# First attention's queries and keys: transposes on TensorE replaced by 32x32 turns on VectorE and an exchange through HBM

## The chip, the cores and the metric

The kernel runs on one core of a Trainium2 chip. Five engines work side by side, each with its own list of instructions: TensorE (PE, matrix products; PEld is its loading of the stationary operand), VectorE (DVE), ScalarE (ACT), GpSimd (POOL), and SyncE (SP), which here only issues DMAs. They meet through semaphores. A DMA that SP issues is spread over 16 DMA engines, and its semaphore tells when the bytes have landed. The metric is the device time of one execution in microseconds, before: 926.08, the median of three (924.59 to 926.23).

## The reference

Two decoder layers over 256 positions of width 1024, in float32. Each layer is `x += 1/2 SwiGLU`, `x += attention`, `x += 1/2 SwiGLU`, every part behind an RMSNorm. The change lies in the first layer's attention:

```python
q, k, v = jnp.split(u @ w_qkv, [D_MODEL, 2 * D_MODEL], axis=-1)
q = apply_partial_rope(q.reshape(B, S, DIFF_HEADS, 2, DIFF_SUB_DIM), cos, sin)
k = apply_partial_rope(k.reshape(B, S, DIFF_HEADS, 2, DIFF_SUB_DIM), cos, sin)
s = jnp.einsum('bqhcd,bkhcd->bhcqk', q_blk, k).astype(f32) * scale      # 8 heads, 2 parts of 64
a = p[:, :, 0] - lam * p[:, :, 1]
```

The rotation needs positions on the partitions and turns the first 16 of every 64 columns. The scores contract over the 64 columns of a head's part, so both operands must then lie with those columns on the partitions: q and k have to be transposed in between.

## The kernel before

The 256 positions are two blocks of 128 (`pos` 0 and 1). A weight matrix is taken in units of 128 x 2048 numbers (1 MB, two DMAs of 512 KB), of which four are held (`UNITS_HELD`, `slot(u)`). SP loads unit u into `raw` once VectorE has split unit u-4 (semaphore `s_lo`). ScalarE makes its high part `w_hi` (L1359) when TensorE has used the unit that lay there before, VectorE the low part `w_lo` (L1742), and TensorE multiplies each 128 x 512 piece three times (high by high, high by low, low by high; L513). `columns_pass` is such a pass over half a unit column: 12 products.

The order is written out by hand on every engine. In the stage of the change TensorE runs, for `part` 0 (q), 1 (k), 2 (v) and each pos, four passes `i` = 0 to 3; half j of the 1024 columns is ready after i = 2j+1. ScalarE copies a finished bank to SBUF scaled by the norm (`projection`, L1498), GpSimd rotates that half in place (`rope`, L1281 to L1290, then `s_rope`). TensorE transposes it in four 128x128 squares per half against the identity (`qk_transposes`, L574; the name `ident,att` is these, since q_a and k_a lie in the buffer att). ScalarE copies the result from PSUM into `qT` and `kT_a` (`qk_transposed`). `qk_ready(pos)` lets TensorE go on when these copies are done, and the scores follow (L737 puts the mask into the bank, L744 multiplies): heads 0 to 7 of pos 0 behind pass (2, 0, 1), the first round of pos 1 behind pass (2, 1, 1). Other work of TensorE is put between, so that it need not wait.

The transpose by way of HBM is already in use for other data: the residual x before most norms (`x_moved`, L1035 and L1047) and the inner FFN activations (`h_out`, `h_in`, L1006 and L1014). VectorE turns every 32x32 square of a 128x512 half (STREAM_TRANSPOSE), SP writes the 256 KB to HBM (out), waits for that to land, and reads it back with four DMAs of 64 KB (in, `H_READS`) that put the squares into their transposed places.

SP works its list strictly in order: a wait in it holds up every load behind it. Around the change the list is: `x_moved`, units 4 to 11 of w_qkv (`columns`), four units of w_o (`rows(U_WO_A, 4, ...)`), then the next FFN.

Of the kernel before, what the change touches and what calls it, by code (L numbers as in the profile page):

```python
# [38 lines left out]
P = 128  # L39
D = 1024  # L40
# [85 lines left out]
def trunk(nc, a, out):  # L126
    with ExitStack() as ctx:
# [87 lines left out]
        x_landed = [[xn[:, pos, BANK * j:BANK * (j + 1)] for j in range(2)] for pos in range(NPOS)]  # L215
        last_turned = [h[:, pos, CH:2 * CH] for pos in range(NPOS)]
# [4 lines left out]
        kT_a = [f[:, 4 * D:5 * D].rearrange("p (k s) -> p k s", k=HEADS // 2) for f in (att_1, att_2)]  # L221
# [49 lines left out]
        s_land_hi = [sem(f"s_land_hi{i}") for i in range(NPOS)]  # L271
        s_y = sem("s_y")
# [197 lines left out]
        def _(pe):  # L470
# [255 lines left out]
            def scores(layer, pos, r):  # L726
# [12 lines left out]
                for i in range(n):  # L739
                    head = n * r + i  # L740
                    for c, b in enumerate(pair(r)):
                        rows = slice(HD * c, HD * (c + 1))
                        kT = kT_a[head // 4][rows, head % 4, 0:keys] if layer == 0 else kT_b[rows, head // 4, 0:keys]
                        mm = nc.tensor.matmul(bank[b][:, keys * i:keys * (i + 1)], qT[rows, head, own(pos)], kT,  # L744
# [163 lines left out]
            def qk_transposes(which, pos):  # L908

                for j in range(2):  # L910
                    pe.wait_ge(s_rope, rotated(("q_a", "k_a")[which], pos, j))
                    transposes(tiles((q_a, k_a)[which][:, pos, :], j), qk_bank(which, pos, j),
                               ("qkT", which, pos, j))

            def qk_ready(pos):
                for which in range(2):
                    for j in range(2):
                        in_sbuf(pe, ("qkT", which, pos, j))


            for part in range(3):
                u0 = U_QKV + 4 * part
                for pos in range(NPOS):
                    for i in range(4):
# [20 lines left out]
                        if (pos, i) == (0, 2):  # L945
                            qk_transposes(1, 1)
# [47 lines left out]
        def _(sp):  # L994
# [135 lines left out]

            def columns(u0, n_chunks, w, name):
# [1118 lines left out]
```

## Time and profile before

| | |
|---|---|
| times of three executions | 924.59, 926.08, 926.23 us; median 926.08 |
| profiled execution, first to last instruction | 923.1 us; no time of its own is given beside the span, and the median is 3.0 us above the span |
| PE busy / PEld busy | 99% / 81% of the span |
| DVE, ACT, POOL busy | 62%, 51%, 10% |
| chain that ended last | PE 95%, DVE 2%, issue 1%, ACT 1%, DMA 1% |
| DMA | 200.75 MB, 217 GB/s over the span |

In the rows, L followed by a number is a line of the kernel; `bank` is PSUM, `raw` the landed weights. A matmul's record lasts longer than its slot since matmuls are pipelined: the distance of two starts is what one costs. SPq rows are the issue of a DMA by SP; the landing comes later and has its own number.

### The profile page before, as it was taken

Reading aid. Unit: us, or ns where it says so; the run is one execution under the profiler, and the core shown is the slowest. Engines: PE = TensorE matmul, PEld = TensorE weight load, DVE = VectorE, ACT = ScalarE, POOL = GpSimd, SP = SyncE. Lnnn points to the kernel's source line nnn. Section 1 sums busy time; section 2 is a strip of 40 time slices with the busy share of each in tenths; the row PEclk is TensorE's granted clock in tenths of the full one; section 3 lists DMA queues with packets and bytes.
Section 4 is the critical chain, followed back from the end, with each engine's and each line's share of the span. In section 5 each row is a group of like instructions: output and inputs, shape, how many; then the busy total and the mean of one; then the engine's idle time right before and its main releaser. Section 6 shows DMA issues by size and latency. Waiting matters only on the chain.

```text
span 923.1 us, 11582 instructions
## 1 busy us (share of the span) xinstructions
PE 913.7 (99%) x4235; PEld 749.6 (81%) x4235; DVE 568.9 (62%) x616; ACT 471.4 (51%) x638; POOL 94.8 (10%) x172
## 2 busy tenths in 40 slices
PE   9999999999999999999999999999999999999997
PEld 7888888878878888888888888888876778888885
DVE  5656663674587756665468566654578775656542
ACT  6544543465686645444445545433468664444431
POOL 1100006534311100000002000000030010000000
PEclk9999999999999999999999999999999999999999
DMA  9798677656522788876557788874672288888621
GB/s 307 247 300 250 228 254 229 214 193 230 184 92 92 221 264 269 248 256 225 184 177 242 235 250 249 305 244 167 198 274 93 92 278 257 264 248 287 223 83 45
DMA packets 166877, 200.75 MB, mean 217 GB/s; under 512 B 14840, under 2 KB 136768, under 8 KB 166832
## 3 DMA queue, kind: packets, MB, share of 16 engines
q1 hardware_dynamic: 165872, 199.27, 66.5%
q0 software_dynamic: 512, 0.36, 0.5%
q8 instruction: 27, 0.44, 0.2%
q10 hardware_dynamic: 448, 0.53, 0.2%
q14 instruction: 18, 0.15, 0.0%
HBM read 183.34 MB, written 16.78 MB: 217 GB/s over the span
## 4 chain that ended last, share of the span: by engine, by line
PE 95%; DVE 2%; issue 1%; ACT 1%; DMA 1%; SPq 0%; POOL 0%; POOLq 0%; ACTq 0%
PE bank L513 59%; PE bank L552 19%; PE bank L558 9%; PE bank L574 2%; PE bank L744 1%; PE bank L617 1%; DVE w_lo L1742 1%; PE bank L797 1%; PE bank L719 1%; PE bank L775 1%; DMA x<-in_x 1%; PE bank L737 1%; DVE xT_lo L1774 0%; ACT w_hi L1359 0%; DVE x L1789 0%
## 5 line engine op out<-in xcount | busy, mean ns | idle before, releaser
L1742 DVE TENSOR_TENSOR w_lo<-raw,w_hi 128x2048 fp32r<-128x2048 f32 x153 | 349.5, 2292 | 193.8 <-ACT w_hi L1359 193.5
L1359 ACT ACTIVATE w_hi<-raw 128x2048 fp32r<-128x2048 f32 x154 | 294.7, 1917 | 194.5 <-PE bank L558 100.0
L513 PE MATMUL bank<-w_hi,xT_hi 128*128 128x512 f32 x816 | 319.4, 391 | 0.9 <-DVE w_lo L1742 0.9
L513 PE MATMUL bank<-w_lo,xT_hi 128*128 128x512 f32 x816 | 317.6, 389 | 0.0
L513 PE MATMUL bank<-w_hi,xT_lo 128*128 128x512 f32 x816 | 307.9, 389 | 0.0
L513 PEld LDWEIGHTS bank<-w_hi,xT_hi 128*128 128x128 f32 x816 | 153.2, 188 | 34.1 <-DVE w_lo L1742 2.3
L513 PEld LDWEIGHTS bank<-w_hi,xT_lo 128*128 128x128 f32 x816 | 153.2, 188 | 32.2
L513 PEld LDWEIGHTS bank<-w_lo,xT_hi 128*128 128x128 f32 x816 | 153.2, 188 | 31.4
L552 PE MATMUL bank<-w_hi,hT_hi 128*128 128x512 f32 x348 | 135.6, 390 | 0.0
L552 PE MATMUL bank<-w_lo,hT_hi 128*128 128x512 f32 x348 | 135.4, 389 | 0.0
L558 PE MATMUL bank<-w_hi,hT_lo 128*128 128x512 f32 x348 | 107.2, 389 | 0.0
L1414 ACT ACTIVATE hT_hi<-xn 128x512 f32 (+1 forms) x40 | 25.0, 625 | 108.6 <-DMA xn<-h_bounce 108.6
L558 PEld LDWEIGHTS bank<-w_hi,hT_lo 128*128 128x128 f32 x348 | 65.3, 188 | 13.6
L552 PEld LDWEIGHTS bank<-w_lo,hT_hi 128*128 128x128 f32 x348 | 65.3, 188 | 13.5
L552 PEld LDWEIGHTS bank<-w_hi,hT_hi 128*128 128x128 f32 x348 | 65.3, 188 | 13.5
L1193 POOL TENSOR_SCALAR ms<-ss 128x1 f32<-128x1 f32 x13 | 10.8, 831 | 594.7 <-ACT junk L1378 594.6
L1851 DVE TENSOR_TENSOR hT_lo<-xn,hT_hi 128x512 f32 (+1 forms) x40 | 27.5, 688 | 55.2 <-ACT hT_hi L1414 55.0
L1835 DVE SCALAR_TENSOR_TENSOR h<-bank,rstd,silu 128x256 f32<-128x256 f32 x88 | 41.6, 477 | 28.2 <-ACT silu L1408 28.2
L1408 ACT ACTIVATE silu<-bank,rstd 128x256 f32<-128x256 f32 x88 | 40.1, 462 | 32.1 <-PE bank L513 32.1
L1378 ACT ACTIVATE junk<-x 128x1024 bf16<-128x1024 f32 x13 | 13.7, 1055 | 44.4 <-DVE x L1789 23.0
L1843 DVE STREAM_TRANSPOSE silu<-h 128x512 f32<-128x512 f32 x40 | 28.5, 712 | 1.4
L552 PE MATMUL bank<-w_hi,xT_hi 128*128 128x512 f32 x64 | 26.3, 411 | 0.1
(182 smaller groups left out, 601.5 us busy)
## 6 DMA issues: line engine op xcount, KB each, us to landing
raw<-in_ffn_w_down SPq DMA_DIRECT2D x88, 512.0 KB, 5.1
raw<-in_ffn_w_gate SPq DMA_DIRECT2D x86, 512.0 KB, 5.9
raw<-in_ffn_w_up SPq DMA_DIRECT2D x86, 512.0 KB, 7.2
raw<-in_a_w_qkv SPq DMA_DIRECT2D x24, 512.0 KB, 5.4
h_bounce<-silu SPq DMA_DIRECT2D x40, 256.0 KB, 6.5
xn<-h_bounce SPq DMA_DIRECT2D x160, 64.0 KB, 3.4
xn<-x_bounce SPq DMA_DIRECT2D x64, 64.0 KB, 2.0
raw<-in_a_w_o SPq DMA_DIRECT2D x8, 512.0 KB, 5.2
```

The costliest lines, as they stand in the source:

```text
L513: mm = nc.tensor.matmul(bank[b][:, :], xs[:, kt, own(pos)], ws[:, slot(u), cols], start=(kt == 0 and i == 0), stop=(kt == KT - 1 and i == 2))
L552: nc.tensor.matmul(bank[acc(pos, j)][:, :], lhs_hi[:, kt, own(pos)], ws[:, slot(u), cols], start=(kt == 0 and i == 0), stop=False)
L558: mm = nc.tensor.matmul(bank[acc(pos, j)][:, :], lhs_lo[:, kt, own(pos)], w_hi[:, slot(u), cols], start=False, stop=(kt == n_kt - 1))
L574: mm = nc.tensor.transpose(bank[b][:, P * i:P * (i + 1)], src, ident[:, :])
L1359: nc.scalar.activation(w_parts(u)[0], raw[:, slot(u), :], ACT.Copy).then_inc(s_hi, 1)
L1378: nc.scalar.activation(junk[:, :], x[:, pos, :], ACT.Square, accum_out=ss[:, pos:pos + 1]).then_inc(s_ss, 1)
L1408: nc.scalar.activation(silu_of(pos, j, g), bank[acc(pos, j)][:, 0:CH], ACT.Silu, scale=rstd[:, pos:pos + 1]).then_inc(s_silu, 1)
L1414: nc.scalar.activation(hT_hi[:, bass.ds((g + turn) * 4, 4), own(pos)].rearrange("p t (q s) -> p t q s", q=4), landed[pos].rearrange("p (q ...
L1742: nc.vector.tensor_tensor(lo, raw[:, slot(u), :], hi.bitcast(F32), ALU.subtract).then_inc(s_lo, 1)
L1835: nc.vector.scalar_tensor_tensor(out=h[:, pos, CH * j:CH * (j + 1)], in0=bank[b][:, CH:2 * CH], scalar=rstd[:, pos:pos + 1], in1=silu_of(p ...
L1843: nc.vector.transpose(turned[pos].rearrange("p (q t s) -> p t q s", q=4, t=4), h[:, pos, :].rearrange("p (t q s) -> p t q s", t=4, q=4)).t ...
L1851: nc.vector.tensor_tensor(hT_lo[:, tile, own(pos)].rearrange("p t (q s) -> p t q s", q=4), landed[pos].rearrange("p (q t s) -> p t q s", q ...
```

## The change

TensorE's 32 transposes of q and k and ScalarE's eight copies of them are gone. In their place, for each of q and k, each pos and each half j: VectorE turns the 32x32 squares of the rotated half into `xn` (`qk_turn`), SP writes it to HBM (`qk_out`, 256 KB) and reads it back with four DMAs of 64 KB (`qk_in`) into `qk_landed`, at the place of the former qT and kT_a. `qk_ready` waits for these landings. A landed half holds four heads; for q the positions of the four are interleaved one by one (`"p (s t) -> p t s"`, t = 4), for k in runs of 32 (`"p (a t s) -> p t a s"`), and the score product reads them so.

```diff
-        def qk_bank(which, pos, j):
-
-            return acc(1, j) if (which, pos) == (1, 1) else 4 + 2 * (pos if which == 0 else 0) + j
+        def qk_tile(which, pos, head, c):
+
+            wide = qk_landed[which][head // 4][HD * c:HD * (c + 1), :]
+            if which == 0:
+                return wide.rearrange("p (s t) -> p t s", t=4)[:, head % 4, own(pos)]
+            return wide.rearrange("p (a t s) -> p t a s", t=4, s=P // 4)[:, head % 4, 0:4 * pos + 4, :]
...
             def qk_ready(pos):
-                for which in range(2):
-                    for j in range(2):
-                        in_sbuf(pe, ("qkT", which, pos, j))
+                pe.wait_ge(s_qk_landed[pos], 2 * 2 * H_READS * 16)
...
-                        if (part, pos, i) == (1, 0, 3):
-                            qk_transposes(0, 0)
-                        if (part, pos, i) == (1, 1, 0):
-                            qk_transposes(0, 1)
...
-                        if (pos, i) == (0, 0):
-                            qk_transposes(1, 0)
...
-                        if (pos, i) == (0, 2):
-                            qk_transposes(1, 1)
...
+            def qk_out(which, pos, j):
+
+                sp.wait_ge(s_qk_turned, half_no(pos, j) + 2 * NPOS * which)
+                sp.dma_start(qk_bounce[which, pos, j], qk_turned[pos][j]).then_inc(s_qk_bounced[j], 16)
+
+            def qk_in(which, pos, j):
+
+                sp.wait_ge(s_qk_bounced[j], 16 * (2 * which + pos + 1))
+                src = qk_bounce[which, pos, j].rearrange("(a i) (q n) -> q i a n", a=4, q=H_READS)
+                own_part = qk_landed[which][j][:, BANK * pos:BANK * (pos + 1)]
+                for q in range(H_READS):
+                    dst = own_part[32 * q:32 * (q + 1), :].rearrange("p (a n) -> p a n", a=4)
+                    sp.dma_start(dst, src[q]).then_inc(s_qk_landed[pos], 16)
...
+                        if u == U_QKV + 7:
+                            qk_exchanged(0, 0)
+                        if u == U_QKV + 11:
+                            qk_exchanged(0, 1)
+                            qk_exchanged(1, 0)
...
             rows(U_WO_A, 4, a["a_w_o"][0])
+            qk_exchanged(1, 1)
...
-            qk_transposed(0, 0)
             split(u_v)
-            qk_transposed(0, 1)
...
+            def qk_turn(which, pos, j):
+
+                dve.wait_ge(s_rope, rotated(("q_a", "k_a")[which], pos, j))
+                if which == 1:
+                    dve.wait_ge(s_qk_bounced[j], 16 * (pos + 1))
+                src = (q_a, k_a)[which][:, pos, BANK * j:BANK * (j + 1)]
+                order = ("p (q s t) -> p t q s", "p (q t s) -> p t q s")[which]
+                nc.vector.transpose(qk_turned[pos][j].rearrange(order, q=4, t=4),
+                                    src.rearrange("p (t q s) -> p t q s", t=4, q=4)).then_inc(s_qk_turned, 1)
...
-            for i in range(4, 12):
+            qk_turn(0, 0, 0)
+            qk_turn(0, 0, 1)
+            for i in range(4, 8):
                 split(U_QKV + i)
+            for which, pos in ((0, 1), (1, 0)):
+                for j in range(2):
+                    qk_turn(which, pos, j)
+            for i in range(8, 12):
+                split(U_QKV + i)
+            qk_turn(1, 1, 0)
+            qk_turn(1, 1, 1)
```

`qk_exchanged(which, pos)` is both outs, then the ins of half 0, then those of half 1.

SP's list from the end of `x_moved` to the first loads of the next FFN (`raw` is the landing place of weights, qk_bounce the HBM buffer, att the scores' operands), before:

```order
L1047 DMA xn<-x_bounce 32x4x128 x8
L1001 DMA raw<-in_a_w_qkv 128x2x512 x16
L1001 DMA raw<-in_a_w_o 128x1024 x8
L1001 DMA raw<-in_ffn_w_gate 128x4x256
L1001 DMA raw<-in_ffn_w_up 128x4x256
```

and now:

```order
L1041 DMA xn<-x_bounce 32x4x128 x8
L995 DMA raw<-in_a_w_qkv 128x2x512 x8
L1128 DMA qk_bounce<-xn 128x512 x2
L1137 DMA att<-qk_bounce 32x4x128 x8
L995 DMA raw<-in_a_w_qkv 128x2x512 x8
L1128 DMA qk_bounce<-xn 128x512 x2
L1137 DMA att<-qk_bounce 32x4x128 x8
L1128 DMA qk_bounce<-xn 128x512 x2
L1137 DMA att<-qk_bounce 32x4x128 x8
L995 DMA raw<-in_a_w_o 128x1024 x8
L1128 DMA qk_bounce<-xn 128x512 x2
L1137 DMA att<-qk_bounce 32x4x128 x8
```

Units 8 to 11 of w_qkv (the second x8) now stand behind the exchange of q of pos 0, and the four units of w_o behind the exchanges of q of pos 1 and k of pos 0; k of pos 1 stands behind w_o.

On TensorE, before pass (2, 0, 1) the transposes of k of pos 0 stood between two passes (`ident` is the identity); after it came the scores of pos 0, which open with the mask. Before:

```order
L513 MATMUL bank<-w_hi,xT_lo 128x512
L574 MATMUL bank<-ident,att 128x128 [waits s_read4,s_rope]
L574 MATMUL bank<-ident,att 128x128 x3
L574 MATMUL bank<-ident,att 128x128 [waits s_read5,s_rope]
L574 MATMUL bank<-ident,att 128x128 x3
L513 MATMUL bank<-w_hi,xT_hi 128x512 [waits s_lo]
...
L513 MATMUL bank<-w_hi,xT_lo 128x512
L737 MATMUL bank<-mask_a,identb 128x512 [waits s_read4,s_read5,s_mask]
L737 MATMUL bank<-mask_a,identb 128x512 [waits s_read5]
```

and at the scores now:

```order
L521 MATMUL bank<-w_hi,xT_hi 128x512
L521 MATMUL bank<-w_lo,xT_hi 128x512
L521 MATMUL bank<-w_hi,xT_lo 128x512
L745 MATMUL bank<-mask_a,identb 128x512 [waits s_read4,s_qk_landed0,s_mask]
L745 MATMUL bank<-mask_a,identb 128x512 [waits s_read5]
```

The eight transposes are gone, and the mask product waits for the landings of q and k of pos 0.

## Rows read from the trace of the kernel before

**Rows 1.** The page: busy time by engine, and the last chain by engine.

```profile
PE 913.7 (99%) x4235; PEld 749.6 (81%) x4235; DVE 568.9 (62%) x616; ACT 471.4 (51%) x638; POOL 94.8 (10%) x172
PE 95%; DVE 2%; issue 1%; ACT 1%; DMA 1%; SPq 0%; POOL 0%; POOLq 0%; ACTq 0%
```

**Rows 2.** The last chain in order of time (start us, us, what), 190 to 310 us.

```profile
223.23 0.88 PE bank L574 x8
...
227.72 10.93 PE bank L513 x48
...
248.39 0.87 PE bank L574 x8
```

**Rows 3.** Timeline of PE where the scores begin: start us, us, engine, line, what.

```profile
242.10 0.60 PE L737 MATMUL bank<-mask_a,identb 128*128 128x512 bf16 x2
242.63 1.16 PE L744 MATMUL bank<-att 64*128 64x128 f32 x16
...
259.32 0.38 PE L737 MATMUL bank<-mask_a,identb 128*128 128x256 bf16 x2
259.63 1.13 PE L744 MATMUL bank<-att 64*128 64x256 f32 x8
```

**Rows 4.** Timeline of SP, 101 to 110 us: an h_bounce out behind loads.

```profile
101.23 0.80 SPq L1001 DMA_DIRECT2D raw<-in_ffn_w_down  x2
102.37 0.33 SPq L1006 DMA_DIRECT2D h_bounce<-silu  x1
109.27 0.80 SPq L1014 DMA_DIRECT2D xn<-h_bounce  x2
```

**Rows 5.** Landing of those two loads, then of that out, by line.

```profile
DMA to landing us min/median/max: 6.1/6.5/7.0
DMA to landing us min/median/max: 6.9/6.9/6.9
```

**Rows 6.** x_moved before this stage: SP's timeline, the ins' line view, the landing of an out (L1035).

```profile
194.23 3.67 SPq L1047 DMA_DIRECT2D xn<-x_bounce  x8
L1047 SPq DMA_DIRECT2D xn<-x_bounce x8: 319/432/457, 194.2 to 197.5; - x8
DMA to landing us min/median/max: 1.9/2.0/2.2
DMA to landing us min/median/max: 2.0/2.0/2.0
```

**Rows 7.** Line L1001, 197.9 to 202.2 us: units 4 to 7 of w_qkv.

```profile
L1001 SPq DMA_DIRECT2D raw<-in_a_w_qkv x8: 432/469/648, 198.0 to 201.7; - x8
DMA to landing us min/median/max: 3.9/6.9/10.9
```

**Rows 8.** Line L1001, 676.4 to 680.3 us: four units of the second w_o.

```profile
L1001 SPq DMA_DIRECT2D raw<-in_b_w_o x8: 427/431/475, 676.4 to 679.8; - x8
DMA to landing us min/median/max: 3.4/7.4/10.1
```

**Rows 9.** Timelines of ACT, POOL and DVE: who stands near the added turns.

```profile
236.02 1.92 ACT L1359 ACTIVATE w_hi<-raw 128x2048 fp32r<-128x2048 f32 x1 [0.80 <-PE bank L513]
203.43 0.46 POOL L1290 TENSOR_TENSOR att<-rot 128x128 f32<-128x128 f32 x1
225.13 0.45 POOL L1290 TENSOR_TENSOR att<-rot 128x128 f32<-128x128 f32 x1
206.23 2.29 DVE L1742 TENSOR_TENSOR w_lo<-raw,w_hi 128x2048 fp32r<-128x2048 f32 x1 [5.11 <-ACT w_hi L1359]
L1843 DVE STREAM_TRANSPOSE silu<-h x40: 704/711/715, 34.2 to 850.9; 128x512 f32<-128x512 f32 x40
```

**Rows 10.** Busy time by stretch, the granted clock behind POOL's column.

```profile
916.90:919.30 2.40, 0.00 (x0) 0.00 (x0) 0.95 (x4) 0.85 (x5) 0.55 (x1) 1.00 0.00 0
919.40:923.00 3.60, 0.00 (x0) 0.00 (x0) 0.58 (x1) 0.61 (x1) 0.00 (x0) 0.50 0.39 146
```

More of the change, by code:

```diff
@@ L215, in trunk @@
         x_landed = [[xn[:, pos, BANK * j:BANK * (j + 1)] for j in range(2)] for pos in range(NPOS)]
+        qk_turned = [[xn[:, pos, BANK * j:BANK * (j + 1)] for j in range(2)] for pos in range(NPOS)]
+        qk_bounce = nc.dram_tensor("qk_bounce", (2, NPOS, 2, P, BANK), F32).ap()
         last_turned = [h[:, pos, CH:2 * CH] for pos in range(NPOS)]
@@ L220, in trunk @@
         qT = att_2[:, 2 * D:4 * D].rearrange("p (k s) -> p k s", k=HEADS)
-        kT_a = [f[:, 4 * D:5 * D].rearrange("p (k s) -> p k s", k=HEADS // 2) for f in (att_1, att_2)]
+        qk_landed = [[att_2[:, 2 * D:3 * D], att_2[:, 3 * D:4 * D]], [att_1[:, 4 * D:5 * D], att_2[:, 4 * D:5 * D]]]
         pT = att_1[:, 0:2 * D].rearrange("p (r n) -> p r n", r=2)
@@ L271, in trunk @@
         s_land_hi = [sem(f"s_land_hi{i}") for i in range(NPOS)]
+        s_qk_turned = sem("s_qk_turned")
+        s_qk_bounced = [sem(f"s_qk_bounced{j}") for j in range(2)]
+        s_qk_landed = [sem(f"s_qk_landed{pos}") for pos in range(NPOS)]
         s_y = sem("s_y")
@@ L742, in scores @@
                         rows = slice(HD * c, HD * (c + 1))
-                        kT = kT_a[head // 4][rows, head % 4, 0:keys] if layer == 0 else kT_b[rows, head // 4, 0:keys]
-                        mm = nc.tensor.matmul(bank[b][:, keys * i:keys * (i + 1)], qT[rows, head, own(pos)], kT,
+                        if layer == 0:
+                            q, kT = [qk_tile(which, pos, head, c) for which in range(2)]
+                        else:
+                            q, kT = qT[rows, head, own(pos)], kT_b[rows, head // 4, 0:keys]
+                        mm = nc.tensor.matmul(bank[b][:, keys * i:keys * (i + 1)], q, kT,
                                               start=False, stop=(i == n - 1), skip_group_check=True)
@@ L906, in _ @@
             ffn(0, U_FFN1_0, "ln_ffn1_0", "ln_mix_0")
-            def qk_transposes(which, pos):
-                for j in range(2):
-                    pe.wait_ge(s_rope, rotated(("q_a", "k_a")[which], pos, j))
-                    transposes(tiles((q_a, k_a)[which][:, pos, :], j), qk_bank(which, pos, j),
-                               ("qkT", which, pos, j))
             def qk_ready(pos):
-                for which in range(2):
-                    for j in range(2):
-                        in_sbuf(pe, ("qkT", which, pos, j))
+                pe.wait_ge(s_qk_landed[pos], 2 * 2 * H_READS * 16)
             for part in range(3):
@@ L1129, in rows, with qk_exchanged @@
                     load(u0 + i, [(dst[:, k, :], view[:, 2 * i + k, :]) for k in range(2)])
+            def qk_out(which, pos, j):
[8 more added lines that the diff above has]
+                    sp.dma_start(dst, src[q]).then_inc(s_qk_landed[pos], 16)
+            def qk_exchanged(which, pos):
+                for j in range(2):
+                    qk_out(which, pos, j)
+                for j in range(2):
+                    qk_in(which, pos, j)
             def columns(u0, n_chunks, w, name):
@@ L1580, in projection @@
                 ins.then_inc(s_read[acc(pos, j)], 1)
-            def qk_transposed(which, pos):
-                for j in range(2):
-                    dst = qT[:, 4 * j:4 * j + 4, own(pos)] if which == 0 else kT_a[j][:, :, own(pos)]
-                    transposed(dst, qk_bank(which, pos, j), ("qkT", which, pos, j))
             u_v = U_QKV + 8
@@ L2094, in _ @@
             landed_lo("ln_mix_0", 1)
-            for i in range(4, 12):
+            qk_turn(0, 0, 0)
+            qk_turn(0, 0, 1)
+            for i in range(4, 8):
                 split(U_QKV + i)
+            for which, pos in ((0, 1), (1, 0)):
+                for j in range(2):
+                    qk_turn(which, pos, j)
[3 more added lines that the diff above has]
+            qk_turn(1, 1, 1)
             maxima(0, 0, 0)
```

2 lines of the change are left out of this document (removed).

## The prediction

> **What bounds the kernel now.** I read the page first: TensorE is busy for 913.7 us of the 923.1 us span and makes 95% of the last chain [rows 1]. Whatever leaves TensorE's list is therefore won, and whatever it waits for is lost in full, at any place. Then the chain in order of time, in the stage of the change: it is TensorE without a break, and the transposes of q and k stand in it as four groups of two banks, 0.88 us each [rows 2]. Next, where TensorE wants the operands: the scores of pos 0 begin at 242.10, the first round of pos 1 at 259.32 [rows 3]. Last SP's timeline, since the operands will come by its queue. There the reader is to see two things. An exchange in a quiet queue is quick: an out lands 2.0 us after its issue, the eight ins take SP 3.7 us (194.23 to the next load at 197.95), and each lands 2.0 us after its own issue [rows 6]. Behind loads it is not. The out of h_bounce issued at 102.37 landed 6.9 us later, at 109.3, when the loads issued just before it (the second at 101.6, 7.0 us to landing) had landed at 108.6; SP stood still until 109.27, and only then issued the ins [rows 4, 5]. DMAs of SP's queue land in the order of issue, and an out lands 0.7 us behind the last load ahead of it.
>
> **What is removed.** Four groups of transposes on TensorE: 4 x 0.88 = 3.5 us [rows 2], of which 3 x 0.88 = 2.6 us lie before the scores of pos 0 and 0.9 us between these and those of pos 1. Without a wait TensorE would ask for the operands at 242.1 - 2.6 = 239.5 and at 259.3 - 3.5 = 255.8. ScalarE's eight copies cost nothing today, as TensorE never waits for them here, and their going gives nothing.
>
> **What VectorE adds.** Eight turns; a turn of the same size takes 0.71 us [rows 9]. The first two end about 204.7 (the rotation of the second half ends at 203.43 + 0.46), before the split at 206.23, for which VectorE waits 5.11 us today. The next four fall into VectorE's long idle time between the splits of units 7 and 8; the last of them waits for the rotation that ends at 225.58 and is over by 226.3, before ScalarE gives unit 8. The last two end before the maxima, which wait for the scores. So nothing, with TensorE's work as cover. The turned q is written with a step of four numbers, which no row has; were its turn twice as long (1.4 us), the first pair would end at 206.1, still in time, and were it faster nothing would follow.
>
> **What SP's list adds.** Four exchanges, and here the time goes. I follow SP's clock.
>
> *Exchange of q, pos 0.* It stands behind the eight loads of units 4 to 7, issued from 197.95 to 201.7, the last of which lands at 201.7 + 10.9 = 212.6 [rows 7]. The outs are issued at 202.2 and 204.7 and land 0.7 us behind that, at 213.3 and 214.0. SP waits, then needs 3.7 us for the ins: 217.0. Today units 8 to 11 are issued from 208.5 to 217.3; now they start at 217.0, in one burst. A burst of eight such loads lands its last 212.6 - 197.95 = 14.7 us after its first issue [rows 7], so at 231.7. ScalarE wants the last of them at 236.02 - 1.8 = 234.2 [rows 9] (two groups of transposes are gone by then) and the earlier units, landing from 222 on, have 2.5 us or more too. This delay is covered, by some 2.5 us; past that each us would come through to TensorE.
>
> *Exchanges of q, pos 1, and k, pos 0.* The outs of q are issued by 221.5, right behind that burst, and land at 232.4 and 233.1. Ins until 236.1. The outs of k are issued there and, with the queue quiet, land 2.0 us later, at 238.1. Ins from 238.2 to 241.9; the last is issued at 241.5 and lands 2.0 us later: 243.5. TensorE asks at 239.5. A wait of 4.0 us, with the scores and everything behind them queued. TensorE is then 4.0 - 2.6 = 1.4 us later than today.
>
> *Exchange of k, pos 1.* SP issues w_o's eight loads from 241.9 on. A burst of eight lands its last 14.7 us after its first issue by the first such burst [rows 7], 13.5 us by the second (679.8 + 10.1 - 676.4) [rows 8]: 255.4 to 256.6. The outs land at 256.1 to 257.3, the ins end 3.7 us later, and the last lands 1.6 us behind that end: 261.4 to 262.6. TensorE asks at 259.3 + 1.4 - 0.9 = 259.8. A wait of 1.6 to 2.8 us. It then begins the round 2.1 to 3.3 us later than today's 259.32. Since this landing follows from SP's clock alone, it decides the end, and the first wait is contained in it.
>
> Behind this nothing more is exchanged. The next FFN's first load is issued at 259.70 today, on a split of VectorE's; SP is free at about 260 to 261, and TensorE needs that unit only past 300.
>
> **Sum.** TensorE's stretch behind 259 runs 2.1 to 3.3 us later and stays dense, so the span is 923.1 + 2.7 = 925.8. The median stands 3.0 us above that profiled span, so the time is 926.1 + 2.7 = 928.8.
>
> **Unknown costs.** The score product reads q with a step of 16 bytes and k in runs of 32 numbers. No row has the former. Eight score products of pos 0 are 16 loads and passes in about 1.1 us [rows 3], 69 ns each. Bounds: nothing (the same count of numbers; nothing makes it faster either), or each load doubled, +69 ns for the 32 loads of pos 0: 2.2 us, while in pos 1 a pass takes twice as long and covers it. I take nothing: the loads of today are the nearest row. At 2.2 us TensorE would ask for pos 1 at 262.0, inside the second wait, so the upper bound costs the end 0 to 0.6 us. What the rule below would do is this bound. The Trainium skill (Advanced Engine Details and Errata, SBUF Cachelines) states that SBUF is read in lines of 16 bytes and that a read which hits a line only once pays a penalty; this q would do so at every number. No row here shows it. By it the first scores would be slower, and by the sum above most of that would vanish in the second wait.
>
> The clock: after TensorE's last matmul, at 916.8, the granted clock is 1.00 until 919.3 and 0.50 (1.2 instead of 2.4 GHz) from 919.4 [rows 10]. There the engine had been idle since 916.8, 2.5 us before the clock fell, and the first wait is longer than that. At half clock a matmul takes 0.46 instead of 0.23 us (10.93 us for 48 [rows 2]), so a stretch of L us at half clock loses L/2. No row shows how long the chip stays there; between nothing and the whole stretch of 16 us between the two waits, that is 0 to 8 us. The first 1.6 to 2.8 us would again be taken from the second wait. The Trainium skill (TensorE: Matmul & The Clock Gate, HAM oscillation) speaks against such an exchange: waits for DMA between runs of matmuls leave the next run at 1.2 GHz. By it the clock falls in the first wait.
>
> **Rivals.** (A) Forecast: both waits, +2.7 us, 928.8, its own range 927.9 to 930.0; chance 0.5. (B) The exchanges are in time and the 3.5 us are won: 922.6. For it: an exchange in a quiet queue, which takes some 7 us from out to last landing (2.0 + 3.7 + 1.6) [rows 6], and 13 us lie between the rotation of k (225.6) and TensorE's question. Against it: the out that waited behind loads [rows 4, 5]. It needs the outs to pass the loads. Chance 0.1. (C) The chain of waits exists but is 1 to 4 us shorter than I make it, say because the bursts land faster: TensorE waits about once, 4.0 - 3.5 = +0.5 us: 926.6, from 924.3 to 927.9. Chance 0.2. (D) The first wait costs the clock, or strided q costs more than its bound: half clock for 10 us loses 5 us, so the second question comes at 264.8 and decides instead of the landing, 264.8 - 259.3 = +5.5: 931.6. It decides from L = 3.2 us on, where 259.8 + L/2 passes 261.4. For it the clock's fall at the end [rows 10]; against it that other work may bring the clock back quickly. Chance 0.2.
>
> **Range and chances.** A difference below 0.2% (1.9 us, 924.2 to 927.9) is what a measurement of this kernel can't tell from none. Faster is B: 0.1. Same is C, with little of A: 0.2. Slower is most of A, and D: 0.7. The range leaves out B and the far end of D: 924 to 932.5.
>
> **What would show it.** In the profile after: SP issues nothing between about 205 and 213; the second burst of w_qkv starts at 217 instead of being spread from 208.5; TensorE idle 4 us before the first scores, released by a DMA into att, and 2 us before the first round of pos 1; no wait of w_hi for raw in w_qkv; turns of 0.7 us that nobody waits for. Wrong would be: an out that lands 2 us after issue amid the loads (then B); a wait of ScalarE for unit 10 or 11 (then the slower side); longer weight loads in the scores, or 0.50 in the granted clock around 245 (then D).

## The result, and the profile after

| | before | after |
|---|---|---|
| median of the runs, us | 925.49 (924.59 to 926.23, 4 runs) | 930.58 (930.04 to 931.12, 4 runs) |
| profiled span, us | 923.1 | 928.2 |
| mean granted clock | 0.998 | 0.997 |

The kernel after takes 1.0059 times as long, 95% interval 1.0047 to 1.0071: 4.3 to 6.6 us slower. Run once more beside the experiments it gave 929.68 us, ratio 1.0053 (1.0039 to 1.0066).

The page's busy time and the engines of its last chain, against [rows 1]:

```profile
PE 914.3 (98%) x4203; PEld 749.5 (81%) x4203; DVE 575.5 (62%) x624; ACT 467.0 (50%) x630; POOL 95.0 (10%) x172
PE 90%; DVE 4%; issue 2%; DMA 2%; ACT 1%; SPq 1%; POOL 0%; POOLq 0%; ACTq 0%
```

TensorE has 32 instructions less and is still busy for 0.6 us more. So beside idle time there must be work that became longer. SP's timeline, where the forecast lay (start us, us, queue, line, what):

```profile
202.04 3.07 SPq L1128 DMA_DIRECT2D qk_bounce<-xn  x2
212.93 3.64 SPq L1137 DMA_DIRECT2D att<-qk_bounce  x8
216.62 4.17 SPq L995 DMA_DIRECT2D raw<-in_a_w_qkv  x8
220.83 1.46 SPq L1128 DMA_DIRECT2D qk_bounce<-xn  x2
231.04 4.61 SPq L1137 DMA_DIRECT2D att<-qk_bounce  x8
235.69 0.91 SPq L1128 DMA_DIRECT2D qk_bounce<-xn  x2
237.85 3.64 SPq L1137 DMA_DIRECT2D att<-qk_bounce  x8
241.53 4.20 SPq L995 DMA_DIRECT2D raw<-in_a_w_o  x8
245.78 1.18 SPq L1128 DMA_DIRECT2D qk_bounce<-xn  x2
256.29 3.64 SPq L1137 DMA_DIRECT2D att<-qk_bounce  x8
```

Read the gaps: SP stands from 205.1 to 212.93, from 222.3 to 231.04 and from 247.0 to 256.29, each time for an out that lies behind loads. How long after their issue they landed: L1128's first out, its pair in a quiet queue (235.7), its last pair, and the last ins:

```profile
DMA to landing us min/median/max: 10.9/10.9/10.9
...
DMA to landing us min/median/max: 2.1/2.4/2.8
...
DMA to landing us min/median/max: 10.4/10.4/10.5
...
L1137 SPq DMA_DIRECT2D att<-qk_bounce x8: 318/432/433, 256.3 to 259.5; - x8
DMA to landing us min/median/max: 1.8/2.0/2.0
```

The last in was issued at 259.5 and so landed at 261.4 to 261.5. TensorE's timeline, against [rows 3]:

```profile
243.24 0.83 PE L745 MATMUL bank<-mask_a,identb 128*128 128x512 bf16 x2 [3.98 <-issue]
244.00 2.24 PE L755 MATMUL bank<-att 64*128 64x128 f32 x16
246.17 0.93 PE L745 MATMUL bank<-mask_a,identb 128*128 128x512 bf16 x2
247.03 2.13 PE L755 MATMUL bank<-att 64*128 64x128 f32 x16
...
262.13 0.38 PE L745 MATMUL bank<-mask_a,identb 128*128 128x256 bf16 x2
262.44 1.31 PE L755 MATMUL bank<-att 64*128 64x256 f32 x8
```

In brackets stands TensorE's idle time before the line and what ended it; `issue` means that the profile names nothing. Here it is the exchange: the last in of k was issued at 241.06 and landed at 243.15. The first wait is there, 3.98 us. The second is not: at 262.13 nothing stands in brackets, since TensorE came 0.7 us after the landing. In between both rounds of scores took nearly twice as long as before, 2.24 and 2.13 instead of 1.16 us. Two causes offer themselves, and the stretches (busy us of PE, PEld, DVE, ACT and POOL, then the granted clock) don't separate them:

```profile
239.50:241.50 2.00, 0.00 (x0) 0.00 (x0) 0.71 (x1) 0.48 (x1) 0.25 (x1) 1.00 0.46 134
243.50:246.80 3.30, 3.30 (x20) 2.08 (x18) 0.53 (x1) 0.00 (x0) 0.00 (x0) 0.50 1.00 392
246.90:249.00 2.10, 2.10 (x17) 1.94 (x16) 0.83 (x3) 1.20 (x7) 0.00 (x0) 1.00 1.01 406
```

The clock was at half (1.2 GHz) during the first round, but the second round began after it had come back, and was as long. That speaks for the stride of q.

To see where each microsecond lies I took the same matmul in both traces and the difference of their starts. Each kernel has an offset of its own from the first 10 us (it hangs on when x and the first weights land); it stands in the first column, and the other columns have to be read against it.

| us, start minus start of before | at 220 | 241 | 246 | 256 | 285 | 670 | 690 |
|---|---|---|---|---|---|---|---|
| after | -0.29 | -3.00 | 3.74 | 2.81 | 3.21 | 4.19 | 5.02 |
| after, again | -0.50 | -3.22 | 3.43 | 2.52 | 2.98 | 2.99 | 3.94 |
| stride only | -0.10 | -0.10 | 1.85 | 1.85 | 2.24 | 2.25 | 2.61 |
| traffic only | -0.19 | -0.19 | -0.19 | -0.19 | -0.17 | -0.22 | -0.10 |
| busy wait | 0.42 | -2.29 | 3.94 | 3.01 | 4.32 | 4.29 | 4.28 |
| q copied | -0.21 | -2.93 | 3.72 | 2.79 | 2.83 | 3.23 | 4.73 |
| busy wait, q copied | -0.17 | -2.89 | 2.26 | 1.33 | 5.97 | 5.94 | 5.92 |
| outs first | 0.13 | -2.58 | -0.58 | -1.51 | -0.88 | -0.09 | 1.25 |
| outs first, q copied | -0.20 | -2.91 | -2.56 | -3.51 | 0.21 | 0.18 | 1.17 |
| the same, outs of k earlier | -0.22 | -2.93 | -1.16 | -2.11 | -2.09 | -2.10 | -0.53 |

For the kernel after: 2.7 us won by 241, 6.7 us lost by 246 (3.98 in the wait, 2.6 in the rounds and masks), 0.9 won with the fourth group, 0.4 lost in the rounds of pos 1: 3.5 us from the stage, in both profiles of it. A further 1.0 to 1.8 us come only far behind, between 285 and 690.

### The profile page after: what moved, and what is told of

It reads as the page before. It is cut to its first block, busy times and chain, and to the rows that moved or that the text cites. A ratio compares the mean times of both kernels' runs of the same rounds, so it can differ in the third digit from the quotient of the medians.

```text
span 928.2 us, 11539 instructions
## 1 busy us (share of the span) xinstructions
PE 914.3 (98%) x4203; PEld 749.5 (81%) x4203; DVE 575.5 (62%) x624; ACT 467.0 (50%) x630; POOL 95.0 (10%) x172
## 4 chain that ended last, share of the span: by engine, by line
PE 90%; DVE 4%; issue 2%; DMA 2%; ACT 1%; SPq 1%; POOL 0%; POOLq 0%; ACTq 0%
PE bank L521 56%; PE bank L560 18%; PE bank L566 9%; PE bank L582 2%; PE bank L755 2%; DVE w_lo L1754 1%; PE bank L625 1%; DVE xT_lo L1786 1%; PE bank L808 1%; ACT w_hi L1380 1%; DMA x_bounce<-silu 1%; SPq L1041 1%; PE bank L786 1%; PE bank L745 1%; PE bank L900 1%
```

## The experiments

### The stride alone, and the traffic alone

The kernel before, in which ScalarE writes the transposed q interleaved; nothing is exchanged and nothing waits:

```diff
-                    dst = qT[:, 4 * j:4 * j + 4, own(pos)] if which == 0 else kT_a[j][:, :, own(pos)]
+                    dst = q_wide[j][:, :, own(pos)] if which == 0 else kT_a[j][:, :, own(pos)]
+        q_wide = [att_2[:, D * (2 + j):D * (3 + j)].rearrange("p (s t) -> p t s", t=4) for j in range(2)]
```

> The kernel before, with its transposes on TensorE and no exchange; only ScalarE, which copies transposed q out of the banks, writes it so that four heads are interleaved, and the scores load q with a step of four columns, as in the kernel after. The stride alone, with no wait and no fall of the clock. Theory S: the two rounds of position 0 go from 1.16 to about 2.1 us, the four of position 1 from 1.13 to about 1.3, in all about 2.6 us on TensorE: 925.5 becomes 928.1. Rival K: rounds as before, 925.5. A third reading, that ScalarE's interleaved copies are themselves slower and are waited for, would show as waits of TensorE for ScalarE ahead of the scores, not as longer rounds.

927.68 us beside 925.08, ratio 1.0027 (1.0018 to 1.0036): +2.6 us, as theory S had it (it had 928.1). TensorE's timeline, and line L746's weight loads there; below them those of line L744 of the kernel before (ns, min/median/max):

```profile
242.53 2.14 PE L746 MATMUL bank<-att 64*128 64x128 f32 x16
...
245.14 2.14 PE L746 MATMUL bank<-att 64*128 64x128 f32 x16
```

```profile
L746 PEld LDWEIGHTS bank<-att x32: 304/326/328, 242.5 to 246.8; 64*128 64x128 f32 x32
```

```profile
L744 PEld LDWEIGHTS bank<-att x32: 182/188/188, 242.6 to 245.0; 64*128 64x128 f32 x32
```

At full clock and without a wait a round takes 2.14 us: (2.14 - 1.16) / 16 = 61 ns more for each load of q from columns 16 bytes apart, 1.95 us for the 32 of pos 0. The rounds of pos 1 take 1.31 instead of 1.13 us and cost 0.4 us together. No wait for ScalarE appears, so the third reading falls.

The kernel before with all turns and exchanges at the places of the kernel after, landing where nobody reads:

```diff
+                    dst = qk_spare[j][32 * q:32 * (q + 1), :].rearrange("p (a n) -> p a n", a=4)
+                    sp.dma_start(dst, src[q]).then_inc(s_qk_landed[j], 16)
```

> The kernel before, whose scores still read what TensorE transposed; beside it VectorE makes the eight turns and SP issues all exchanges at the places of the kernel after, into columns that nobody reads, so TensorE never waits for them. The price of the turns, of SP's waits and of the traffic by itself. The forecast held this for nothing: 925.5, within 0.3 us. Theory Q (the extra queue work is what costs about 1.7 us behind 480 us in the kernel after, where TensorE's lateness grew from 3.3 to 5.0 us in waits for VectorE and GpSimd, or what delays the weights behind the exchange): 926.5 to 927.5, and the lateness against the kernel before grows at the same places, about 502 and 683 us. Otherwise the growth there belongs to no part of the change that this kernel holds.

925.22 beside 925.08 us, ratio 1.0001 (0.9992 to 1.001), and the lateness stays at -0.2 us throughout. The turns, SP's standing and the 5 us later weights are free of charge. What costs is that TensorE waits for the result, and how q lies.

### Keep the clock, or take the stride away

The kernel after with work for TensorE in the first wait:

```diff
+                            for _ in range(34):
+                                nc.tensor.transpose(bank[7][:, 0:P], ident[:, :], ident[:, :])
                             qk_ready(0)
```

> The kernel after, with 34 transposes of the identity into a free bank ahead of the first wait for landed q and k; no other change. In the kernel after TensorE idled 3.98 us there and the granted clock then stood at 0.5 for 3.4 us (243.46 to 246.87). From the 0.88 us of a group of 8 transposes, 34 take about 3.7 us, so they fill the wait without passing its end. Theory K (the low clock costs most of the time in the score rounds of position 0): the clock stays at 1.0, the round at 244.00 falls from 2.24 to about 1.16, the total by about 1.1 us to 929.5. Theory S (loading strided q sets the rounds, whatever the clock): the round falls from 2.24 to about 2.13, the one behind is unchanged, and the total falls by 0.1 to 0.4 us, to 930.2 to 930.5.

The kernel after with q landing in runs of 32 columns, as k does (VectorE's turns of q then write in such runs too), and copied by ScalarE into consecutive columns (the edit in part):

```diff
+                act.wait_ge(s_q_landed, 2 * H_READS * 16 * (pos + 1))
+                    nc.scalar.activation(qT[:, 4 * j:4 * j + 4, own(pos)].rearrange("p t (a s) -> p t a s", a=4),
+                                         q_wide[j].rearrange("p (a t s) -> p t a s", a=4, t=4), ACT.Copy)
```

> The kernel after, with one thing more: q lands in a spare buffer in runs of 32 columns, as k does, and ScalarE copies it into consecutive columns (4 copies), so that TensorE loads q for the scores from consecutive columns again. All exchanges and their places in SP's queue stay. Theory S (the stride of q slows its loading into TensorE): in the kernel after, both score rounds of position 0 took 2.24 and 2.13 us for 16 matmuls where before they took 1.16, the second of them with the granted clock back at 1.0, and the four rounds of position 1 took 1.31 us where before they took 1.13. With consecutive q the second round falls to 1.16, the first to something between 1.16 and 2.2 (the clock is still low there), the four later ones to 1.13. TensorE would then come to the scores of position 1 at about 261.0, ahead of the last landing (261.45), so a wait of about 0.5 us appears there and eats a part: 1.3 to 1.9 us less than after, about 929. Rival K (the clock, which fell to half for 3.4 us behind the wait of 3.98 us, made the rounds long and q's stride costs nothing): the second round stays at 2.1, the total stays at 930.6.

Both together:

> The run with q copied, with the 34 transposes of the identity in the first wait: consecutive q and the clock kept at 1.0, but the exchange as late as in the kernel after. Theory B (stride and half clock each double a round by themselves, and both together no more than one alone: 2.14 at full clock with the stride, 2.08 at half clock without, 2.24 with both): the two rounds fall to 1.16 us, the masks to 0.61, TensorE leaves the scores of position 0 at about 247.3 instead of 249.1 and comes to those of position 1 at about 260, ahead of the landing at 261.5 to 263.2, so the second wait that was forecast appears, 1.5 to 3 us, and gives most of it back: total 928.7 to 930. Rival: the landing doesn't hold it, and the total falls by the full 2.6 us and more to 927.5 or below.

TensorE's timelines, busy wait first, then q copied, then both:

```profile
239.81 3.87 PE L940 MATMUL bank<-ident 128*128 128x128 f32 x34
244.09 0.61 PE L745 MATMUL bank<-mask_a,identb 128*128 128x512 bf16 x2 [0.40 <-DMA att<-qk_bounce]
244.62 2.14 PE L755 MATMUL bank<-att 64*128 64x128 f32 x16
...
263.22 0.39 PE L745 MATMUL bank<-mask_a,identb 128*128 128x256 bf16 x2 [0.72 <-DMA att<-qk_bounce]
```

```profile
243.76 1.01 PE L748 MATMUL bank<-mask_a,identb 128*128 128x512 bf16 x2 [4.43 <-issue]
244.70 2.08 PE L758 MATMUL bank<-att 64*128 64x128 f32 x16
...
247.68 1.47 PE L758 MATMUL bank<-att 64*128 64x128 f32 x16
```

```profile
244.37 0.61 PE L748 MATMUL bank<-mask_a,identb 128*128 128x512 bf16 x2 [1.28 <-DMA att<-qk_bounce]
244.90 1.16 PE L758 MATMUL bank<-att 64*128 64x128 f32 x16
...
263.68 0.39 PE L748 MATMUL bank<-mask_a,identb 128*128 128x256 bf16 x2 [2.87 <-DMA att<-qk_bounce]
```

With the clock kept and the stride left, a round is 2.14; with the stride gone and the clock at half, 2.08; with both gone, 1.16; with both there, 2.24. Each doubles the round alone, and together they cost hardly more than one. So theory S is right for strided q, whatever the clock, and what theory K names is real too: it shows once the stride is gone.

The totals: busy wait 929.04 (ratio 1.0038, 1.0025 to 1.0051), where I had expected 930.2 or more; q copied 930.25 (1.0056, 1.0044 to 1.0068), where I had expected about 929; both 928.89 (1.0041, 1.0028 to 1.0054), as expected. The table says why so little comes of it. With q copied the last k landed 0.5 us later and the clock fell already in the wait, so the masks take 1.0 us each and the stage still costs 3.0 us. In the other two the second wait appears, the very one that was forecast: 0.72 us, and 2.87 us where TensorE came soonest. In both the landing was later as well, at 263.2 and 263.6 instead of 261.45, because the burst of w_o went out 1.1 us later and took 0.7 to 1.0 us longer; the profile of both together is the slowest execution of its kernel, and half clock followed the wait. Busy wait's better total is not from the stage (3.9 us there, against 3.5) but from the stretch behind 285 us, where it loses nothing.

### Where the first wait comes from

Only the first outs moved, ahead of units 6 and 7:

```diff
+                        if u == U_QKV + 5:
+                            qk_out(0, 0, 0)
+                            qk_out(0, 0, 1)
                         if u == U_QKV + 7:
-                            qk_exchanged(0, 0)
+                            qk_in(0, 0, 0)
+                            qk_in(0, 0, 1)
```

> The kernel after, with one change of place: the two outs of q of position 0 are issued behind units 4 and 5 of w_qkv, ahead of units 6 and 7, and only the ins stay behind unit 7; nothing else is moved, and q stays strided. Theory W (the place in SP's queue makes the first wait): the outs land behind two units less, near 207 to 208 instead of 212.9 and 213.5, the loads of units 8 to 11 start near 212 instead of 216.6, every later link of the chain comes some 5 us sooner, and k of position 0 lands near 238.3, ahead of TensorE's asking (239.5). The wait of 3.98 us goes, with it the half clock behind it (masks 0.61 instead of 0.83 and 0.93), and what stays is the stride: rounds of 2.14 as in the run with the stride alone. Total as the kernel before less 3.5 us of transposes plus 2.6: 924.6 to 925.6. Rival V (the chain is held by something else, as units 6 and 7 that now start 4 us later and hold TensorE, or VectorE's later turns): the wait moves to another place and the total stays at 928 or above.

930.22 us, ratio 1.0045 (1.0031 to 1.0059): no gain in the median, rival V. Its eight executions scatter from 925.4, which is where theory W had it, to 931.7, and the profiled one is the slowest and runs 2.3 us late from its first 15 us on. SP's timeline:

```profile
204.57 3.13 SPq L1128 DMA_DIRECT2D qk_bounce<-xn  x2
...
215.44 8.61 SPq L995 DMA_DIRECT2D raw<-in_a_w_qkv  x8
224.20 1.87 SPq L1128 DMA_DIRECT2D qk_bounce<-xn  x2
232.37 3.65 SPq L1137 DMA_DIRECT2D att<-qk_bounce  x8
```

SP no longer stands for the landing of the first outs and comes to the loads of units 8 to 11 sooner, but now takes 8.6 us to issue them, the last pair not before 223.2: in pairs and with gaps, as in the kernel before, where each pair stood for its raw buffer. The two gaps end when VectorE has split units 6 and 7 (218.58 and 223.14), whose last halves landed at 214.3 and 218.9 instead of 209.7 and 212.3, since they were issued behind the outs. The next outs land at 232.4 against 231.0 in the kernel after, in an execution that runs 2.6 us later than that one: by this estimate 1.2 of the 5 us are left. The outs of k of pos 0 then took 4.0 us in a quiet queue, where those of the kernel after took 2.1 and 2.8, and TensorE's first wait is still 3.18 us. So the first link alone did not free the chain in this profile; how the fastest execution escaped is open.

The other links: the outs of q of pos 1 behind unit 9, those of k of pos 0 ahead of the ins of q (each pair of outs with semaphores of its own, left out here):

```diff
+                        if u == U_QKV + 9:
+                            qk_out(0, 1, 0)
+                            qk_out(0, 1, 1)
                         if u == U_QKV + 11:
-                            qk_exchanged(0, 1)
-                            qk_exchanged(1, 0)
+                            qk_out(1, 0, 0)
+                            qk_out(1, 0, 1)
+                            qk_in(0, 1, 0)
+                            qk_in(0, 1, 1)
+                            qk_in(1, 0, 0)
+                            qk_in(1, 0, 1)
```

> The kernel after with another order in SP's queue: the outs of q of position 1 are issued behind unit 9 of w_qkv, the outs of k of position 0 behind unit 11, ahead of the ins of q of position 1 instead of behind them (each pair of outs has semaphores of its own, so that this order is safe). q stays strided. In the kernel after the outs of k were turned by 226.0 and issued at 235.7, because SP stood at the wait for the outs of q, which landed at 231.0 behind units 8 to 11. Theory W (SP's waits in that order are the first wait): outs of k issued near 226.1, landed near 232.5 behind unit 11, its ins issued by 236.2 and landed near 238, ahead of TensorE's asking at 239.5; the w_o loads go out at 236 instead of 241.5, and k of position 1 lands near 256.5. Both waits and the half clock are gone, rounds of 2.14 us and masks of 0.61 stay: the kernel before less 3.4 (four groups of transposes) plus 2.65 (the stride): 923.9 to 925.3. Rival V (another link holds the chain, as the raw buffers of units 8 to 11 did when only the first outs were moved): the first wait stays above 2 us and the total above 927.

```profile
239.58 0.59 PE L745 MATMUL bank<-mask_a,identb 128*128 128x512 bf16 x2
240.10 2.14 PE L755 MATMUL bank<-att 64*128 64x128 f32 x16
...
258.03 0.39 PE L745 MATMUL bank<-mask_a,identb 128*128 128x256 bf16 x2
```

No wait, masks of 0.6, rounds of 2.14: theory W and S side by side. 926.04 beside 925.12, ratio 1.0009 (1.0000 to 1.0018). The stage ends 1.0 us ahead of before, as worked out; the total is 0.7 us above the range expected; in its profile 2.1 us are lost behind 285 us.

The exchanges in GpSimd's own queue, without and with q copied:

> The kernel after, with all outs and ins issued by GpSimd from its own DMA queue, each exchange right behind the rotations of its half, and none in SP's queue, whose weight loads run as before the change. q stays strided. Theory W (SP's queue order makes both the late landings and the wait): an out no longer lands behind the weight loads issued ahead of it, so k of position 0, rotated at 236.0 and turned by 237, lands within some 6 us of that, between 241 and 243 as GpSimd issues its ins behind the landing of the outs, and the wait is between 1.5 and 3.5 us instead of 3.98; k of position 1 (rotated by 240) lands by 250, far ahead of its use at 259.8. Total 926.5 to 929. Rival E (the 16 DMA engines are the limit, not the queue: outs take 8 to 11 us beside a burst of weights from any queue): the q exchanges hold GpSimd, the rotations of k come later, and the wait grows beyond 4 us: 931 or more.

> The run before it with ScalarE's copies of q into consecutive columns on top: no stride. If the wait stays below about 2.5 us and no half clock follows, rounds of 1.16 us and 1.13 us come back, and it is 2.6 us less than the run with GpSimd's queue alone: 924 to 926.5. If the half clock still follows the wait, a round takes 2.1 us even from consecutive columns (as in the run with q copied, 2.08) and it is only 0.7 to 1.2 us less.

936.75 (ratio 1.0123, 1.0108 to 1.0137) and 935.34 (1.0105, 1.009 to 1.0119). The first is as slow as rival E had it, though its outs took 5.5 to 6.9 us and not 8 to 11, and TensorE also stood 3.01 us at 237.2 for a split of VectorE's; the second lies 1.4 us below it, near the 0.7 to 1.2 expected if half clock follows the wait, and it does: its rounds take 2.08 us. GpSimd's timeline of the first:

```profile
203.91 0.69 POOL L1292 DMA_DIRECT2D qk_bounce<-xn  x1
205.41 0.54 POOL L1292 DMA_DIRECT2D qk_bounce<-xn  x1 [0.81 <-DVE xn L1970]
211.07 4.38 POOL L1301 DMA_DIRECT2D att<-qk_bounce  x8 [5.11 <-DMA qk_bounce<-xn]
...
233.76 0.46 POOL L1284 TENSOR_TENSOR att<-rot 128x128 f32<-128x128 f32 x1
...
236.81 4.35 POOL L1301 DMA_DIRECT2D att<-qk_bounce  x8 [0.98 <-DMA qk_bounce<-xn]
```

Even in a queue with nothing ahead the outs took 5.5 to 6.9 us beside the weights; GpSimd stood for it and spent 4.4 us on issuing the ins, and the rotations queued behind came later (line L1284): the second half of k of pos 0 was rotated at 234.2, against 225.6 before. The rule of the forecast, that an out lands just behind the loads of its own queue, holds, but leaving that queue doesn't make it a 2 us transfer.

### A better version, and once more the kernel after

The order with the outs first and q copied:

> The same order in SP's queue, and q copied into consecutive columns by ScalarE on top. If the wait is gone the clock stays at 1.0 and nothing doubles a round: rounds of 1.16 and 1.13 us, the kernel before less the 3.4 us of the four groups: 921.4 to 922.8, faster than both kernels. If the stride were not the cause of the long rounds, it would be as slow as the run before it. If a wait above some 2.8 us is left, half clock follows and it loses about 2 us more.

924.72 beside 925.12, ratio 0.9997 (0.9988 to 1.0006), 1.9 us above the range expected. Up to 256 us it was as expected (3.3 us ahead of before), but now TensorE comes so early that the second wait appears, and half clock with it, behind 1.95 us of idle time where the expectation had half clock only above some 2.8 (the clock in the second fence, 0.69, is the mean over a fall to 0.50 at 259.1):

```profile
257.93 0.39 PE L748 MATMUL bank<-mask_a,identb 128*128 128x256 bf16 x2 [1.95 <-DMA att<-qk_bounce]
```

```profile
257.90:261.00 3.10, 3.07 (x14) 2.01 (x15) 1.37 (x4) 0.51 (x1) 0.00 (x0) 0.69 0.96 318
```

So the outs of k of pos 1 went behind the second of w_o's four units:

```diff
+                    if u0 == U_WO_A and i == 1:
+                        qk_out(1, 1, 0)
+                        qk_out(1, 1, 1)
```

> The run with the outs first and q copied, with one more change of place: the outs of k of position 1 are issued behind the second of the four units of w_o instead of behind the fourth; its ins stay behind the fourth. In that run the last in landed at 257.88, TensorE stood 1.95 us for it ahead of the scores of position 1, and behind the wait one round took 1.32 us and the projection around it was slow too: its lateness against the kernel before rose by 3.7 us between 256 and 285 us (from -3.51 to +0.21). Theory: k of position 1 is turned by 240.5, so the outs are issued near 240.5 and land near 247 behind two units (w_o unit 1 landed at 246.4) instead of at 253.4; ins issued by 247.5 to 251, landed near 253, ahead of TensorE's asking at 256.0; the wait and the half clock behind it are gone and all of the 3.4 us of the removed groups stays: about -3.3 us at 285 us, and with 0 to 1.5 us given back in late waits further on (as in the runs of before this one) 921.5 to 923.5, faster than both kernels. Rival: SP, standing for the turn of k at 240.5, issues the last two units of w_o later, and their arrival holds TensorE: no gain, 924.5 or more.

923.29 beside 925.05 us, ratio 0.9978 (0.9969 to 0.9987): faster than both kernels, 1.8 us below before, 0.1 to 0.3%. The second wait is gone. At 285 us its profile is 1.9 us ahead of before and not the 3.3 expected: a first wait of 1.62 us is left (the last in of k landed at 240.9), after which the clock stayed at 1.00. Up to there its SP list is that of the run before it, which had 0.2 us of it; there the outs of k landed at 233.1, here at 235.6, behind a slower burst:

```profile
240.95 0.59 PE L748 MATMUL bank<-mask_a,identb 128*128 128x512 bf16 x2 [1.62 <-issue]
...
257.22 0.38 PE L748 MATMUL bank<-mask_a,identb 128*128 128x256 bf16 x2
```

> The kernel after, unchanged, once more. Two things are open from its first profile: TensorE's lateness against the kernel before grew from 3.3 us at 280 us to 3.7 at 502 and to 5.0 at 683 us, in waits far behind the change. If this is scatter of DMA landings from one execution to the next, another profile shows other growth there (between 0 and 2 us, at other places) and the median stays within 930 to 931 less the scatter; if it belongs to the change, the same two steps appear at the same two places.

929.68 us. The stage costs 3.5 us again. Of the two late steps one came back: TensorE stood before the transposes of the second attention's input, as it did in the first profile. In both an out of x_bounce, in a quiet queue, landed 3.5 to 3.7 us after its issue instead of 2.0 [rows 6]. From the first profile, TensorE's line, and the landings of all transfers of x_bounce from 665 to 690 us:

```profile
687.82 0.63 PE L582 MATMUL bank<-ident,xn 128*128 128x128 f32 x4 [0.64 <-POOL xn L1311]
```

```profile
DMA to landing us min/median/max: 1.8/2.0/3.7
```

It also came in every other profile in which TensorE waits idle or the outs go first, and in the two with GpSimd's queue (3.2 to 4.2 us), but not in the two with busy wait, the first of which has the same SP list as the kernel after. So it isn't the place in the list. The kernel before has such a landing too, 3.5 us behind an out issued at 660.1, as have stride only and traffic only (4.2 and 4.1 us), at the exchange before this one, where it costs TensorE nothing or little. As far as these profiles tell (one of each version, two of the kernel after), the exchange that is hit goes with the version, so this loss may belong to the change after all, by a way that no run shows. The eleven runs of the last version lie in two clusters, five from 922.3 to 922.6 and five from 924.0 to 924.4 with one between, about this much apart. That fits a transfer that is late in some executions of one kernel and not in others. Neither reading is shown; 0.8 to 0.9 of the 5.1 us hang on it, and another 0.6 in the first profile on the step near 505 us, which the second lacks.

## Why the prediction was right, and which steps were not

The forecast was 928.8 us with 924.0 to 932.5 around it, and slower as the likely side. Measured were 930.58 us. The result lies above the forecast's own 927.9 to 930.0, between it and rival D's 931.6. The mechanism of the first wait stands; the second wait, which was to set the time, was replaced by TensorE's own lateness.

- **What is removed.** Right: 2.7 us by 241 and 0.9 by 256, against 2.6 and 0.9.
- **What VectorE adds.** Right that it costs nothing. The turns of q took 1.1 us, those of k 0.7; the bound of 1.4 had allowed for it.
- **SP's list up to the first wait.** Right link by link: outs landed at 212.9 and 213.5 (forecast 213.3, 214.0), the burst went out from 216.6 (217.0), k's ins from 237.9 (238.2), the last landed at 243.15 (243.5). The wait was 3.98 us (4.0). The outs-first order, which takes SP's standing away, takes the wait away.
- **The second wait, the step that failed.** "It decides the end": it did not. The landing came at 261.45 (forecast 261.4 to 262.6), but TensorE asked only at 262.13 and not at 259.8. That is how rival D had the end decided, and the prediction's upper bound for the stride had put the question at 262.0. The wait exists as a limit: it appeared with 0.72, 1.95 and 2.87 us in three other versions, in which TensorE came sooner for its own start and, in the first and the last, the landing was about 2 us later too.
- **The stride of q, the term that was mis-sized.** Taken as 0; measured alone +2.6 us (2.3 by 285 us in its profile: 1.95 in pos 0, 0.4 in pos 1). The upper bound of 2.2 us for pos 0 was nearly right. I chose the wrong end because I took the nearest row, which had no stride, and because I expected the second wait to swallow the rest. "In pos 1 a pass takes twice as long and covers it" was wrong too: the four rounds grew by 0.18 us each, of which 0.4 in all came through. The Trainium skill (Advanced Engine Details and Errata, SBUF Cachelines) had said that a read which uses each 16-byte line only once pays; the runs agree, at 61 ns per load of 64 x 128 numbers.
- **The clock.** It fell, as rival D and the Trainium skill (TensorE: Matmul & The Clock Gate, HAM oscillation) had it, at 243.5 for 3.4 us. In the kernel after it cost only some 0.6 us, nearly all in the masks (0.83 and 0.93 against 0.61 us), since the loads of strided q took as long at full clock. Without the stride it costs up to 0.9 us a round.
- **The sum.** The stage gave +3.5 us, against +2.7 forecast: the landing alone would have made 2.5 (261.5 - 259.3, and 0.3 for this execution's earlier start), TensorE's own lateness adds 0.6, the stride in pos 1 another 0.4. Another 1.0 and 1.8 us came far behind in the two profiles, of which the prediction says nothing. The result is nearer to the forecast than its terms are: 3.98 (wait) + 1.95 + 0.4 (stride) + 0.6 (clock) - 3.5 = 3.4 us, where the forecast had 4.0 - 3.5 + 2.2. And part of the nearness is luck: the change was +5.1 us against +2.7. The step from span to time added 3.0 us, where the runs of the kernel after have 1.8 (930.04 against 928.2); the span itself was forecast at 925.8 and measured at 928.2.
- **Rival B** was a question of order, not of traffic: the traffic alone cost nothing (925.22 against 925.08), and with three pairs of outs moved ahead TensorE's first wait is 1.6 us instead of 4.0 and the second is gone, and with q in consecutive columns the kernel is faster than before.

## What to carry to other kernels

An exchange through HBM on a queue that also carries weights is late by the loads ahead of its out, and by every wait for a landing that the queue makes before the next out: put each out into the list where its data is ready, and let the ins follow later (4 of the 5 us here). When you move an operand, look at how the engine that reads it will step through it; a copy by an idle engine into consecutive columns was free (four of 0.6 us on ScalarE; TensorE reached the scores as early as without them, -2.93 against -3.00 at 241), the stride was 2.6 us. And of limits that end near each other, taking one away shows the next: keeping the clock or copying q gained 0.5 us or less in the stage while the exchange was late; copying q and the last move of an out together were worth 2.7 us once it came early (926.04 to 923.29).

## What the runs showed of the hardware

- Loading a 64 x 128 f32 operand into TensorE with a step of 16 bytes took 326 ns in the record instead of 188 (stride only), and 61 ns more of the engine's time; VectorE's 32x32 turns with such a step in what they write took 1.1 instead of 0.7 us.
- Half clock and strided loading each bring a round from 1.16 to 2.08 and 2.14 us; both at once give 2.24.
- The granted clock fell to 0.50 during TensorE's waits or within 1.5 us behind them when these were of 5.38, 4.43, 3.98, 3.56, 3.42, 3.18, 3.11, 2.87 and 1.95 us. It stayed at 1.00 through one of 1.62 us, and through one of 3.01 us at 237.2 in the run with GpSimd's queue. So in these runs the length of the wait alone doesn't tell whether the clock falls.
- An out of 256 KB in GpSimd's otherwise empty queue took 5.5 to 6.9 us beside a burst of weights from SP's queue, and 2.3 us when those had landed.
- An out in a quiet queue now and then lands 3.2 to 4.2 us after its issue instead of 2.0, in the kernel before as well. What makes it late is open.
